# A two-layer encoder step: the squares of the second norm taken in later up pairs, and their sum over channels taken inside the first down tile

### Which function is being tuned?

```python
def rmsnorm(x, g):
    r = lax.rsqrt(jnp.mean(xf * xf, axis=-1, keepdims=True) + NORM_EPS)
    return xf * r * g

def layer(x, ...):
    ...
    x = x + mix @ w_out
    u = rmsnorm(x, g2) @ w_up                      # 1024 -> 4096
    x = x + jnp.square(jax.nn.relu(u)) @ w_down    # 4096 -> 1024
```

### What does the change do?

The squares and their adds are divided otherwise over the three pairs: one, two and two tiles instead of three, three and two. The last three tiles' squares come on ScalarE behind the odd hidden tile of the last pair, and their adds on VectorE behind the low parts of hidden tiles 6 and 7. TensorE sums over the channels inside the first down tile, after the fifth of its eight steps, instead of ahead of it.

```diff
@@ ScalarE, up pairs of the first group @@
                         if first:
-                            for k in range(3 * pi - 3, min(3 * pi, KT)):
+                            for k in range(*((0, 1), (1, 3), (3, 5))[pi - 1]):
                                 squares(k)
@@ ScalarE, behind the last pair @@
                     odd_tile(UP * l + 4 * g + 3, 3)
                     if first:
+                        for k in range(5, KT):
+                            squares(k)
                         act.wait_ge(s_hid, 8 * GROUPS * l + 8)
                         rms_of(2 * l + 1)
@@ VectorE, up pairs of the first group @@
                         if first:
-                            for k in range(max(3 * pi - 3, 1), min(3 * pi, KT)):
+                            for k in range(*((1, 1), (1, 3), (3, 5))[pi - 1]):
                                 add_square(k)
@@ VectorE, behind the last pair @@
                     hid_low(g, 6)
                     hid_low(g, 7)
                     if first:
+                        for k in range(5, KT):
+                            add_square(k)
                         rms_of(2 * l + 1)
@@ TensorE @@
-                def down_tile(g, i):
+                def down_tile(g, i, sums=False):
...
                         ins = products(tile_m + i, lhs, k, k == 0, k == KT - 1, hid_h, hid_l)
+                        if sums and k == 4:
+                            sum_squares(2 * l + 1)
                     ins.then_inc(s_tile, 1)
...
-                sum_squares(2 * l + 1)
                 for i in range(KT):
-                    down_tile(0, i)
+                    down_tile(0, i, i == 0)
```

### Where does the old version spend its time?

One profiled execution on the slowest core, in us unless ns is written; L12 is line 12 of the kernel. 1 busy time (PEld: TensorE's weight loads), 2 busy tenths in 40 slices (PEclk: granted clock), 3 DMA queues, 4 the chain that ended last, 5 costly groups with the idle time before them and its releaser, 6 DMA issues.

```text
span 1372.8 us, 24727 instructions
## 1 busy us (share of the span) xinstructions
PE 1328.5 (97%) x10071; PEld 1289.8 (94%) x10071; DVE 913.4 (67%) x1436; ACT 613.8 (45%) x1038; POOL 80.2 (6%) x67
## 2 busy tenths in 40 slices
PE   5999999998999999999999999999999999999997
PEld 5999898898999999999999989989999999999996
DVE  5666787679557467376666777866974844846733
ACT  4324324457428247156242333344771641733732
POOL 2000001100000000000510000010000000000033
PEclk8999999999999999999999999999999999999998
DMA  6322120032223223132252221202222232222311
GB/s 197 93 68 62 62 63 31 32 88 83 93 62 123 73 82 122 61 92 92 62 122 68 63 83 42 62 32 71 69 93 83 75 100 82 92 92 62 121 61 69
DMA packets 116167, 109.20 MB, mean 80 GB/s; under 512 B 21932, under 2 KB 110452, under 8 KB 115956
## 3 DMA queue, kind: packets, MB, share of 16 engines
q1 hardware_dynamic: 109888, 104.60, 25.1%
q10 hardware_dynamic: 6196, 3.45, 0.9%
HBM read 104.24 MB, written 3.81 MB: 79 GB/s over the span
## 4 chain that ended last, share of the span: by engine, by line
PE 82%; DVE 6%; issue 6%; ACT 3%; POOL 1%; DMA 1%; SPq 0%; POOLq 0%; ACTq 0%; DVEq 0%
PE psum L1530 55%; PE psum L1802 7%; PE psum L1804 7%; PE psum L1803 7%; DMA stage<-in_w_in 1%; DVE z L1155 1%; PE psum L1640 1%; PE psum L1760 1%; POOL nq L490 1%; PE psum L1671 1%; PE psum L1667 1%; PE psum L1658 0%; PE psum L1660 0%; POOL wsv L486 0%; DVE x L1047 0%
## 5 line engine op out<-in xcount | busy, mean ns | idle before, releaser
L1530 PE MATMUL psum<-hid_h,w_hi 128*128 128x288 f32 x1280 | 278.6, 299 | 3.9 <-issue 3.9
L1530 PE MATMUL psum<-hid_h,w_lo 128*128 128x288 f32 x1280 | 275.5, 297 | 0.0
L1530 PE MATMUL psum<-hid_l,w_hi 128*128 128x288 f32 x1280 | 274.9, 297 | 0.0
L1530 PEld LDWEIGHTS psum<-hid_h,w_hi 128*128 128x128 f32 x1280 | 207.2, 190 | 5.0 <-issue 4.4
L1530 PEld LDWEIGHTS psum<-hid_h,w_lo 128*128 128x128 f32 x1280 | 207.3, 190 | 0.0
L1530 PEld LDWEIGHTS psum<-hid_l,w_hi 128*128 128x128 f32 x1280 | 207.1, 190 | 0.0
L1530 PE MATMUL psum<-xh,w_hi 128*128 128x288 f32 x800 | 178.2, 305 | 7.9 <-ACT x L570 7.9
L1445 DVE TENSOR_TENSOR tmp<-psum,rms 128x576 f32<-128x576 f32 x64 | 48.5, 757 | 193.6 <-PE psum L1530 193.5
L1530 PE MATMUL psum<-xh,w_lo 128*128 128x288 f32 x800 | 172.2, 297 | 0.0
L1530 PE MATMUL psum<-xl,w_hi 128*128 128x288 f32 x800 | 172.0, 297 | 0.0
L751 ACT ACTIVATE w_hi<-stage 128x1024 fp32r<-128x1024 f32 x64 | 67.7, 1058 | 222.5 <-PE psum L1530 219.9
(11 more groups left out here) (314 smaller groups left out, 2569.2 us busy)
## 6 DMA issues: line engine op xcount, KB each, us to landing
stage<-in_w_up SPq DMA_DIRECT2D x32, 1024.0 KB, 5.5
stage<-in_w_down SPq DMA_DIRECT2D x32, 1024.0 KB, 5.0
stage<-in_w_in SPq DMA_DIRECT2D x18, 1024.0 KB, 5.2
stage<-in_w_in SPq DMA_DIRECT2D x16, 256.0 KB, 4.6
stage<-in_w_out SPq DMA_DIRECT2D x8, 512.0 KB, 6.2
stage<-in_w_out SPq DMA_DIRECT2D x4, 1024.0 KB, 5.1
z<-in_x_prompt SPq DMA_DIRECT2D x4, 512.0 KB, 5.9
out<-z SPq DMA_DIRECT2D x4, 512.0 KB, 3.7
```

Source lines behind the costliest of these rows:

```text
L1530: ins = M(acc[t % 2][:, a, :], lhs(w), mov[:, k, a * HALF:(a + 1) * HALF], start=first and n == 0, stop=last and n == 2)
```

### How fast was the old version?

| | before |
|---|---|
| median of 3 runs | 1374.21 us (1373.27 to 1374.45) |
| profiled execution | 1374.66 us, span 1372.8 us |
| granted TensorE clock, mean | 0.991 |
| busy TensorE / VectorE / ScalarE / GpSimd | 1328.5 / 913.4 / 613.8 / 80.2 us |
| chain that ended last | PE 82%, DVE 6%, issue 6%, ACT 3% |

### What was expected?

TensorE was taken to set the pace; a 3.1 us wait less a 2.3 us gain made 0.8 us a layer, 1.7 us in all, giving 1375.9 us, range 1373.4 to 1377.6.

### Faster or slower?

Change in run time: +0.4%.

| | before | after |
|---|---|---|
| median of 6 runs each | 1374.33 us (1371.84 to 1376.69) | 1380.18 us (1378.10 to 1382.51) |
| ratio | | 1.004, 95% interval 1.0027 to 1.0053 |
| profiled execution, span | 1372.8 us | 1377.4 us |
| busy TensorE / VectorE / ScalarE | 1328.5 / 913.4 / 613.8 us | 1332.0 / 913.8 / 614.1 us |

The kernel became slower by 0.4%, 5.5 us by the ratio, clear of the 0.2% bound and outside the forecast range. The instruction count is the same, 24727.

A forecast was written before the change was run, and what follows sets the result against it.

The forecast's parts named there:

- The gain: Up pairs of the first group: fewer squares and adds ahead close gaps of 1.5 and 0.8 us, 2.3 us a layer.
- The wait: First down tile: TensorE has five of eight steps done and waits 3.1 us for the sum's late squares and adds.
- The forecast's own times, 359.4 and 356.4 us: First down tile: three dependent adds bring the sum to 359.4 us; TensorE has five steps done at 356.4 us.
- 3.1 - 2.3 = 0.8 us a layer: Net per layer: new wait at the sum less the gain in the up pairs, a loss of 0.8 us.
- the sum costs the same in both places: Sum over channels: moving it inside the first down tile was taken to leave its own cost unchanged.
- the net of 1.7 us: Both layers together: the loss of 0.8 us a layer, given as 1.7 us in all.
- a 0.8 us gap that stays: Second up pair: if its gap stays, the kernel is slower by 3.2 us, at 1377.4 us; slower overall had chance 0.25.
- a later norm that holds up the third down tile: Third down tile: held up by as much, kernel slower by 3.2 us, at 1377.4 us; slower overall had chance 0.25.

### Why was the forecast wrong?

The forecast was no change, 1375.9 us: a gain of 2.3 us a layer in the up pairs, where fewer squares and adds stand ahead of what TensorE waits for, against a new wait of 3.1 us at the sum over the channels. The kernel took 1380.18 us, slower by 0.4%. The cause: the squares and adds of the last three tiles come too late for the sum, TensorE waits 2.9 us for them in each layer, and behind that wait its clock is granted at little over half for some 4 us, which costs another 1.7 us a layer.

- **The gain was right.** TensorE's waits in the up pairs fell from 1.5 + 1.2 + 0.8 + 0.5 us to 1.0 + 0.5 us in the first layer, a gain of 2.5 us, and from 3.6 to 1.5 us, 2.1 us, in the second. With the squares and adds of tiles 5 to 7 left out of the changed kernel it took 1370.68 us, 0.9966 of the kernel before, or 4.7 us less; forecast were 4.6 us.
- **The wait was right.** The chain of the odd hidden tile on ScalarE, the low part on VectorE and three dependent adds was forecast to hold the sum for 3.1 us; the trace has 2.9 us in both layers. The forecast's own times, 359.4 and 356.4 us, are 3.0 us apart and not 3.1, which changes nothing here. The first down tile and the odd hidden tile both came 0.9 us earlier than in the old trace, so that comparing their times there did no harm.
- **The step that failed is "3.1 - 2.3 = 0.8 us a layer".** It priced the wait at its own length and took the matmuls behind it at full speed; that the sum costs the same in both places was part of it, and behind the wait the sum took 1.92 and 2.20 us instead of 1.13. From the sum's start to the sixth pair of matmuls behind it the changed kernel needs 4.0 us in both layers; with the sum in the same place and its input ready it is 2.3 us. The 1.7 us between them were in no term, although the trace of the kernel before already had such stretches: behind a wait of 2.0 us in each layer's output projection its granted clock fell to 0.50. The right sum is 2.9 + 1.7 - 2.3 = 2.3 us a layer, 4.6 us in all, within the measured interval of 3.7 to 7.3 us.
- **That the clock falls because TensorE stands idle is shown.** With 20 throw-away matmuls in the wait the sum starts no earlier after the last add, but the granted clock stays at 1.00, and the kernel takes 1376.66 us, 3.5 us less than the changed one by the medians and 4.1 us by the ratios to the kernel before (two layers times 1.7 us are 3.4). What is then left over the kernel before, a ratio of 1.001 or 1.4 us, is about the net of 1.7 us that was forecast.
- **The place of the sum costs nothing by itself.** With the old division of the squares and only the sum moved into the tile the kernel took 1374.92 us, a ratio of 1.0 (0.9988 to 1.0011). The two other ways to a slower kernel that the forecast named, a 0.8 us gap that stays and a later norm that holds up the third down tile, did not come about: neither wait is in the trace.

The 4.6 us between the two profiled spans are this sum only after two other slow-clock stretches cancel: the changed kernel's execution came out 1.6 us late at 31 to 35 us, where the sum of the first layer's first norm ran at a clock of 0.57 instead of 1.00, and the execution of before lost 1.5 us at 941 to 945 us in the same way. Both lie outside the changed code and differ between executions of unchanged work.

### What carries over to other kernels?

A new wait on TensorE has two prices: its length, and the matmuls behind it if the clock falls. Gaps of 0.5 to 1.5 us spread over the pairs left the granted clock at 1.00 here, while 2.9 us in one piece brought it to little over half, so that gathering small gaps into one large one can lose even where their lengths nearly balance. Before moving work behind a consumer, follow the last operation of the moved chain to its end and compare that with the time at which the consumer arrives; then look in the trace of the kernel before for a wait of about that length and at the granted clock behind it, here 0.50. The mean over the span of one execution hides it (0.991 before, 0.990 after); over several runs it shows, as a median of 0.987 in six runs of the changed kernel against 0.991 in 23 of the kernel before.

### What did the runs show of the hardware?

The granted clock was 1.00 around gaps of up to 1.5 us in the up pairs, and 0.62 and 0.53 in the four microseconds behind the idle 2.9 us of the first layer, 0.54 and 0.56 behind those of the second. The Trainium skill, "TensorE: Matmul & The Clock Gate", Part 1, "What's actually happening", says that a gate halves TensorE's clock to 1.2 GHz when it has not been busy, and, of a kernel's start, that how many matmuls run slowly differs from run to run. The traces agree with both: at the start 11 pairs of matmuls ran at the slow pace in the profiled execution of before, and 7 in that of the changed kernel.

In the middle of the kernel it differs as well. In each layer's output projection TensorE waits 2.0 us before the same product, in all five profiled kernels. Behind nine of these ten waits the clock fell to about half, for instance in both layers of the kernel before (window, length, busy time and instructions of TensorE, its weight loads, VectorE, ScalarE and GpSimd, then granted clock, DMA share, GB/s). At 940 us it fell more than a microsecond after work had begun again at 939.7 us:

```profile
276.00:278.00 2.00, 2.00 (x10) 2.00 (x10) 1.47 (x2) 0.00 (x0) 0.00 (x0) 0.50 0.72 194
...
940.00:942.00 2.00, 2.00 (x15) 2.00 (x14) 2.00 (x6) 0.11 (x1) 0.00 (x0) 0.80 0.00 0
942.00:944.00 2.00, 2.00 (x10) 2.00 (x10) 1.00 (x1) 0.00 (x0) 0.00 (x0) 0.50 0.91 251
944.00:946.00 2.00, 2.00 (x15) 2.00 (x14) 0.76 (x1) 0.00 (x0) 0.00 (x0) 0.85 0.75 176
```

The tenth is the second layer of the changed kernel, where the product began at 943.6 us and stayed at full speed:

```profile
944.00:946.00 2.00, 2.00 (x17) 2.00 (x16) 2.00 (x6) 0.00 (x0) 0.00 (x0) 1.00 0.03 8
```

Nor is 1.5 us a safe length everywhere. In the execution of the kernel without the last three tiles' squares, the first layer's gaps of 1.05 and 0.52 us, at 240 to 244 us with few matmuls between them, were followed by a clock of 0.50; behind the same two gaps the other four executions stayed at 1.00:

```profile
244.00:246.00 2.00, 2.00 (x5) 0.89 (x5) 0.24 (x1) 0.37 (x1) 0.00 (x0) 0.50 0.78 299
```

No run here shows where the limit lies. The stretch at 941 us cost 1.5 us, and those behind the new waits 1.7 us each, as much as many a change to a kernel of this kind.
